# First two tiles in one dense order, conv taken one tile sooner, last remainders on VectorE, bf16 casts of the norm last

## The diff under test

In the start, the odd squares move from GpSimd to VectorE, and so does the split of the first half unit; VectorE's bf16 casts come behind all its low parts; TensorE takes the high products of both first tiles and then both remainders, with seven warm-up products instead of five and one more behind the first product of each of the first two k. The taps of the first group are loaded ahead of weight unit 2, and ScalarE splits unit 2 behind the first sigmoid. In the loop, VectorE takes the conv of pair m-1 in turn m, not m+1. In the norm, the casts to CB follow all CL. In the last down projection, VectorE makes both halves of LO, ScalarE splits a unit ahead of the squares of the tile before, and the output is multiplied in three wide pieces.

```diff
@@ -134,15 +134,13 @@
 HI_AT = [sum(NPIECES[:u]) for u in range(NU + 1)]
 PIECES = [(u, part) for u in range(NU) for part in range(NPIECES[u])]
 
-POOL_PIECES = [(u, part) for u, part in PIECES if (u, part) == (0, 0) or u >= U_DN1 + AHEAD and part == 1]
-DVE_PIECES = [piece for piece in PIECES if piece not in POOL_PIECES]
 FIRST = 2
-WARM, WARM_NORM = 5, 14
+WARM, WARM_NORM = 7, 12
 BANKS = 5
 HALF_BANKS = 3
 SQS = 3
 CH_ACT = 4
-Y_DVE = 5
+Y_PARTS = ((0, 3), (3, 6), (6, KT))
 ROOTS = (0, "layer norm", 1, 2, 3, 4)
 
...
@@ -486,9 +480,9 @@
             sp.dma_start(MASK[:, :], a["mask"]).then_inc(s_mask, 16)
             sp.dma_start(HS[:, :, 0:HIST], a["hist"]).then_inc(s_hist, 16)
             sp.dma_start(STF[:, :, :, :], a["state_ffn"]).then_inc(s_mask, 16)
-            load(2)
             load_taps(0)
             load_taps(1)
+            load(2)
             load(3)
             load_taps(2)
             for n in range(SETS, 2 * KT):
@@ -523,11 +517,10 @@
                 load(u)
             sp.wait_ge(s_c2, 2 * FT)
             sp.dma_start(a["gates"], GK[:, :, :, :]).then_inc(s_st_out, 16)
-            stores = 0
-            for ready, first, end in ((s_y, 0, 2), (s_y, 2, Y_DVE), (s_yp, Y_DVE, KT)):
-                sp.wait_ge(ready, end if ready is s_y else end - Y_DVE)
+            stores = len(Y_PARTS)
+            for i, (first, end) in enumerate(Y_PARTS):
+                sp.wait_ge(s_y, i + 1)
                 sp.dma_start(a["y"][:, first:end, :], Y[:, first:end, :]).then_inc(s_st_out, 16)
-                stores += 1
             sp.wait_ge(s_st_conv, 16 * 2)
             sp.wait_ge(s_st_out, 16 * (5 + stores))
...
@@ -613,7 +606,6 @@
                 square(KT + m, CONV[:, m, :])
 
             table(ACT.Sigmoid)
-            split_hi(U_PW1 + AHEAD)
             act.wait_ge(s_par, 16)
             for m in range(KT):
                 if m >= 1:
@@ -623,6 +615,8 @@
                     act.wait_ge(s_glu, m - 1)
                 F_(SG[:, m % 2, :], GA[:, m % 2, :], ACT.Sigmoid, bias=par(PB1 + KT + m)).then_inc(s_sig, 1)
                 phases(m)
+                if m == 0:
+                    split_hi(U_PW1 + AHEAD)
                 if m >= 1:
                     conv_columns(m - 1, 0)
                     conv_columns(m - 1, 1)
@@ -774,8 +768,9 @@
                 elif f < FT - 1:
                     split_hi(U_DN1 + f - (FT - 3), 0)
             mid_hi(1, FT - 1, MF1, MIDP[:, 0, FT - 1, :], MIDB1[:, FT - 1, :])
+            split_hi(U_DN1 + AHEAD)
             for m in range(KT):
-                split_hi(U_DN1 + m + AHEAD)
+                split_hi(U_DN1 + m + AHEAD + 1)
                 if m == KT - 1:
                     table(ACT.Sqrt)
...
@@ -829,25 +823,31 @@
             dve.wait_ge(s_gains, 16)
             for m in range(KT):
                 h_lo(0, m, m, 0)
+                if m % 2 == 1:
+                    v.tensor_tensor(square_at(m, NX), X[:, m, :], X[:, m, :], ALU.mult).then_inc(s_sqv, 1)
+            for m in range(KT):
                 h_bf16(m, 0)
+            split_lo(0, 0)
             split_lo(0, 1)
             token_scale(0, NX, False)
             for u in range(1, AHEAD):
                 split_lo(u, 0)
                 split_lo(u, 1)
-
             dve.wait_ge(s_par, 16)
-            dve.wait_ge(s_hist, 16)
-            taps = PAR[:, PTAP:PTAP + KT * CW].rearrange("p (m k) -> p m k", m=KT)
-            v.tensor_tensor(HTMP[:, :, :], HS[:, :, 0:HIST], taps[:, :, 0:HIST], ALU.mult).then_inc(s_own, 1)
-            dve.wait_ge(s_own, 1)
-            v.tensor_reduce(HSB[:, :], HTMP[:, :, :], AX, ALU.add).then_inc(s_own, 1)
-            dve.wait_ge(s_own, 2)
-            bias = PAR[:, PBDW:PBDW + KT]
-            v.tensor_copy(TAIL[:, :, 0:UNUSED], bias.unsqueeze(2).broadcast_to((P, KT, UNUSED)))
-            v.tensor_tensor(TAIL[:, :, UNUSED], HSB[:, :], bias, ALU.add).then_inc(s_hs, 1)
-            dve.wait_ge(s_hs, 1)
             dve.wait_ge(s_mask, 16 * 2)
+
+            def tail_begun():
+
+                dve.wait_ge(s_hist, 16)
+                taps = PAR[:, PTAP:PTAP + KT * CW].rearrange("p (m k) -> p m k", m=KT)
+                v.tensor_tensor(HTMP[:, :, :], HS[:, :, 0:HIST], taps[:, :, 0:HIST], ALU.mult).then_inc(s_own, 1)
+                dve.wait_ge(s_own, 1)
+                v.tensor_reduce(HSB[:, :], HTMP[:, :, :], AX, ALU.add).then_inc(s_own, 1)
+                dve.wait_ge(s_own, 2)
+                bias = PAR[:, PBDW:PBDW + KT]
+                v.tensor_copy(TAIL[:, :, 0:UNUSED], bias.unsqueeze(2).broadcast_to((P, KT, UNUSED)))
+                v.tensor_tensor(TAIL[:, :, UNUSED], HSB[:, :], bias, ALU.add).then_inc(s_hs, 1)
+                dve.wait_ge(s_hs, 1)
 
             taps_done = [0]
 
@@ -911,10 +911,6 @@
                 v.tensor_tensor(SUMQ[:, :], SUMQ[:, :] if m > 1 else square_at(KT, N0), square_at(KT + m, N0), ALU.add).then_inc(s_sqd, 1)
 
             for m in range(KT):
-                if m >= 2:
-                    take_conv(m - 2)
-                if m >= 3:
-                    add_conv(m - 2)
                 if m >= 4:
                     add_square_of(m - 3)
                 dve.wait_ge(s_mm, 2 * m + 1)
@@ -929,15 +925,18 @@
                 v.scalar_tensor_tensor(GLU[:, m, :], VA[:, m % 2, :], par(PB1 + m), SG[:, m % 2, :], ALU.add, ALU.mult).then_inc(s_glu0, 1)
                 dve.wait_ge(s_glu0, m + 1)
                 v.tensor_tensor(GLU[:, m, 0:HALO], GLU[:, m, 0:HALO], MASK[:, 0:HALO], ALU.mult).then_inc(s_glu, 1)
+                if m == 0:
+                    tail_begun()
                 if m == 2:
                     first_mean_taken()
                 if m >= 1:
                     taps_of(m - 1)
+                    take_conv(m - 1)
+                if m >= 2:
+                    add_conv(m - 1)
                 if m < KT - 1:
                     split_lo(U_PW1 + m + AHEAD, 0)
                     split_lo(U_PW1 + m + AHEAD, 1)
-            take_conv(KT - 2)
-            add_conv(KT - 2)
             add_square_of(KT - 3)
             dve.wait_ge(s_glu, KT)
...
@@ -970,7 +969,6 @@
                     v.tensor_copy(CH[:, m, :], CS[:, m % 2, 0:N0]).then_inc(s_hh, 1)
                     dve.wait_ge(s_hh, KT + m + 1)
                 v.tensor_tensor(CL[:, m, :], CS[:, m % 2, 0:N0], CH[:, m, :].bitcast(F32), ALU.subtract).then_inc(s_hl, 1)
-                v.tensor_copy(CB[:, m, :], CH[:, m, :].bitcast(F32)).then_inc(s_cb, 1)
 
             centre(0)
             dve.wait_ge(s_root, ROOTS.index("layer norm") + 1)
@@ -990,6 +988,8 @@
             divide(3)
             for m in range(5, KT):
                 parts_of(m)
+            for m in range(KT):
+                v.tensor_copy(CB[:, m, :], CH[:, m, :].bitcast(F32)).then_inc(s_cb, 1)
 
             def take_pw2(m):
                 residual(TILE0[U_PW2] + m, m, m, C0, par(PB2 + m))
@@ -1243,6 +1243,7 @@
             split_lo(U_DN1 + 1, 1)
             for m in range(KT):
                 split_lo(U_DN1 + m + AHEAD, 0)
+                split_lo(U_DN1 + m + AHEAD, 1)
 
                 t = TILE0[U_DN1] + m
                 dve.wait_ge(s_mm, t + 1)
@@ -1253,8 +1254,9 @@
             dve.wait_ge(s_res, 4 * KT)
             token_scale(4, N3, False)
             dve.wait_ge(s_yg, KT)
-            for m in range(Y_DVE):
-                v.tensor_tensor(Y[:, m, :], Y[:, m, :], RS[:, 0, 0:N3], ALU.mult).then_inc(s_y, 1)
+            for first, end in Y_PARTS:
+                y = Y[:, first:end, :]
+                v.tensor_tensor(y, y, RS[:, 0, 0:N3].unsqueeze(1).broadcast_to((P, end - first, N3)), ALU.mult).then_inc(s_y, 1)
 
         @block.gpsimd
         def _(pool):
@@ -1273,18 +1275,6 @@
                     g.tensor_tensor(SQA[:, 0:w], SQ[:, (n - 1) % SQS, 0:w] if m == 1 else SQA[:, 0:w], SQ[:, n % SQS, 0:w],
                                     ALU.add).then_inc(s_sqa, 1)
 
-            def split_lo(u, part):
-                lo, hi = pieces(u)[part]
-                pool.wait_ge(s_hi, HI_AT[u] + part + 1)
-                g.tensor_tensor(LO[:, u % PARTS, lo:hi], raw_unit(u)[:, lo:hi], HI[:, u % PARTS, lo:hi].bitcast(F32),
-                                ALU.subtract).then_inc(s_lop, 1)
-
-
-            for m in range(1, KT, 2):
-                if m == KT // 2 + 1:
-                    split_lo(0, 0)
-                pool.wait_ge(s_x[m // 2], 16)
-                g.tensor_tensor(square_at(m, NX), X[:, m, :], X[:, m, :], ALU.mult).then_inc(s_sqp, 1)
             pool.wait_ge(s_mu, 1)
             for m in range(KT // 2, KT):
                 g.tensor_tensor(CONV[:, m, :], CONV[:, m, :], MU[:, :], ALU.subtract).then_inc(s_pcentred, 1)
@@ -1355,16 +1345,7 @@
             pool.wait_ge(s_st_out, 16 * 4)
             pool.wait_ge(s_mm, TILE0[U_IN1])
             gate_steps(1, N2, G1, T11, T21, SL1)
-            for m, u in enumerate(range(U_DN1 + AHEAD, NU)):
-                split_lo(u, 1)
-                if m >= 2:
-                    add_squares(5, N3, m - 1, m)
```

(60 more changed lines are left out.)

## The program it belongs to

```python
def _trunk(x, ...):                       # two layers; a prompt (1 x 1024) and a sample (8 x 1) share the weights
    h = _rmsnorm(x, norm_mix[0])          # conv module, D_MODEL = 1024
    a = h @ w_pw1 + b_pw1                 # 1024 -> 2048: the first two tiles are the first of these
    glu = a[..., :D] * sigmoid(a[..., D:])
    c = silu(_layernorm(causal_dwconv(concat([hist, glu]), w_dw, b_dw), ln_g, ln_b))   # width 31
    x = x + c @ w_pw2 + b_pw2
    x = x + conv_ffn(_rmsnorm(x, norm_ffn[0]))      # 1024 -> 2 x 2816, conv of width 3, silu gate, 2816 -> 1024
    x = x + sliding_window_attention(_rmsnorm(x, norm_mix[1]))
    x = x + conv_ffn(_rmsnorm(x, norm_ffn[1]))      # its last product is the last down projection
    y = _rmsnorm(x, norm_final)
```

## Baseline

| | |
|---|---|
| median of 3 runs | 531.23 us (531.0 to 531.73) |
| profiled execution, time and span | 534.43 us, 532.6 us |
| busy: PE, DVE, ACT, POOL | 504.4, 387.5, 320.0, 163.8 us |
| PE busy, granted clock, 10 to 15 us | 2.96 of 5 us, 0.66 |
| the same, 15 to 20 us | 3.59 of 5 us, 0.50 |
| the same, 20 to 25 us | 5.00 of 5 us, 0.82 |
| DVE busy, 60 to 70, 80 to 90 and 90 to 100 us | 8.81, 8.86, 8.79 of 10 us |
| first product of tiles 1 to 7 of the last down projection starts at | 492.96, 496.97, 501.00, 505.02, 509.27, 514.26, 519.24 us; the last tile ends at 524.4 us |
| one split of 128x1408 on DVE with GpSimd idle, at 487.16 us | 1.61 us |
| final products with RS: DVE x5, POOL x3 | 1.81 us, 1.41 us |

### Profiler output for the unedited kernel

One profiled execution on the slowest core, in us unless ns is written; L12 is line 12 of the kernel. 1 busy time (PEld: TensorE's weight loads), 2 busy tenths in 40 slices (PEclk: granted clock), 3 DMA queues, 4 the chain that ended last, 5 costly groups with the idle time before them and its releaser, 6 DMA issues.

```text
span 532.6 us, 11453 instructions; the slowest of 8 cores (527.1 to 532.6 us)
## 1 busy us (share of the span) xinstructions
PE 504.4 (95%) x4254; PEld 472.1 (89%) x4254; DVE 387.5 (73%) x782; ACT 320.0 (60%) x706; POOL 163.8 (31%) x251
## 2 busy tenths in 40 slices
PE   5899999989999999999999999999899999997983
PEld 3798999978989999999999999998788999997983
DVE  1779998868988876767773865458857888888663
ACT  3664544546567877767773643502766777777662
POOL 1200000002214644444450110222322444444794
PEclk9699999989999999999999999999999999998997
DMA  7997787790476655446665452277504999999901
GB/s 160 307 284 199 208 241 221 239 290 30 108 158 229 223 186 213 173 170 216 259 219 216 162 184 80 61 253 214 135 1 153 306 336 340 346 328 340 358 38 41
DMA packets 20465, 109.47 MB, mean 206 GB/s; under 512 B 4434, under 2 KB 6994, under 8 KB 9786
## 3 DMA queue, kind: packets, MB, share of 16 engines
q1 hardware_dynamic: 20410, 108.74, 63.7%
HBM read 107.29 MB, written 1.45 MB: 204 GB/s over the span
## 4 chain that ended last, share of the span: by engine, by line
PE 58%; DVE 11%; POOL 9%; issue 9%; DMA 5%; SPq 3%; ACT 3%; DVEq 0%; POOLq 0%; ACTq 0%
PE PS L1390 15%; PE PS L1392 14%; PE PS L1406 14%; PE PS L1474 6%; POOL T L1314 3%; DMA RAW<-in_w_pw 3%; PE PS L1592 2%; DVE LO L796 2%; POOL LO L1279 2%; PE PS L1678 2%; ACT HI L552 2%; DMA TAPS<-in_w_taps 2%; POOL SL L1303 2%; DVE HP L801 1%; POOL SQA L1273 1%
## 5 line engine op out<-in xcount | busy, mean ns | idle before, releaser
L796 DVE TENSOR_TENSOR LO<-RAW,HI 128x1024 bf16<-128x1024 f32 (+1 forms) x113 | 149.3, 1338 | 20.5 <-ACT HI L552 19.8
L552 ACT ACTIVATE HI<-RAW 128x1024 fp32r<-128x1024 f32 (+1 forms) x117 | 129.5, 1128 | 15.9 <-PE PS L1406 14.9
L1390 PE MATMUL PS<-HP,HI 128*128 128x260 f32 (+2 forms) x504 | 133.6, 298 | 0.0
L1392 PE MATMUL PS<-HP,HI 128*128 128x260 f32 (+2 forms) x504 | 127.5, 287 | 0.0
L1390 PEld LDWEIGHTS PS<-HP,HI 128*128 128x128 f32 x504 | 95.0, 188 | 1.0
L1392 PEld LDWEIGHTS PS<-HP,HI 128*128 128x128 f32 x504 | 94.9, 188 | 0.1
L1406 PE MATMUL PS<-HB,LO 128*128 128x260 bf16 (+2 forms) x504 | 68.3, 278 | 0.0
L1303 POOL TENSOR_TENSOR SL<-SL,RS 128x260 f32<-128x260 f32 (+1 forms) x44 | 38.6, 877 | 51.6 <-ACT SL L683 51.6
L1406 PEld LDWEIGHTS PS<-HB,LO 128*128 128x128 bf16 x504 | 44.2, 97 | 9.9
L1314 POOL TENSOR_TENSOR T<-T 128x262 f32<-128x262 f32 (+1 forms) x44 | 41.2, 936 | 34.9 <-ACT T L674 34.9
L1474 PE MATMUL PS<-XP,TAPS 128*128 128x130 f32 x372 | 44.6, 281 | 2.2 <-DMA TAPS<-in_w_taps 2.2
(11 more groups left out here) (204 smaller groups left out, 973.9 us busy)
## 6 DMA issues: line engine op xcount, KB each, us to landing
RAW<-in_w_in SPq DMA_DIRECT2D x39, 1024.0 KB, 8.0
RAW<-in_w_dn SPq DMA_DIRECT2D x15, 1408.0 KB, 7.2
RAW<-in_w_pw SPq DMA_DIRECT2D x11, 1024.0 KB, 10.0
TAPS<-in_w_taps SPq DMA_DIRECT2D x14, 704.0 KB, 7.2
XRAW<-in_w_in SPq DMA_DIRECT2D x5, 1024.0 KB, 8.6
RAW<-in_w_q SPq DMA_DIRECT2D x4, 1024.0 KB, 6.3
RAW<-in_w_o SPq DMA_DIRECT2D x3, 1024.0 KB, 6.1
TAPS<-in_w_taps SPq DMA_DIRECT2D x2, 1024.0 KB, 8.1
```

Source lines behind the costliest of these rows:

```text
L552: F_(HI[:, u % PARTS, lo:hi], raw_unit(u)[:, lo:hi], ACT.Copy).then_inc(s_hi, 1)
L796: v.tensor_tensor(LO[:, u % PARTS, lo:hi], raw_unit(u)[:, lo:hi], HI[:, u % PARTS, lo:hi].bitcast(F32), ALU.subtract).then_inc(s_lo, 1)
L1390: mm(out, HI[:, u % PARTS, w], hi[:, k, c:], start=k == 0, stop=False)
L1392: mm(out, HI[:, u % PARTS, w], lo[:, k, c:], start=False, stop=False)
```

## Timing with the edit

Run time went down by 1.0%.

The changed kernel takes 526.61 us (median; 525.53 to 526.97), the kernel before 531.32 us measured beside it: 4.7 us between the medians, and a ratio of 0.9896, 95% interval 0.9879 to 0.9913 (the ratio alone would be 5.5 us). The forecast of 524.5 us was 2.1 us too low; its range held the time. The span of the profiled core falls from 532.6 to 523.7 us, but that execution of before was a long one (534.43 us). The medians of the eight cores, 528.6 and 522.4 us, are the better pair.

What follows compares the result with a forecast made beforehand. PE is busy for 504.4 of the 532.6 us span, so time comes only where it waits or is slowly clocked. Terms 2.6 + 1.1 + 2.6 + 0.4 = 6.7 us; 531.2 - 6.7 = 524.5 us, range 522.5 to 528.0.

Steps and rivals of the forecast that it cites:

- The last down projection: Last down projection: tiles paced at 5.0 us by GpSimd; excess 3.3 us, contention may keep 0.7, gain 2.6 us.
- The output products and the tail: Kernel's end: three wide output products in place of five, beside three on GpSimd, gain 0.4 us.
- The norm: Layer norm: VectorE is the pace; seven 0.21 us casts leave the path, 1.4 us; counted gain 1.1 us.
- The start: First two tiles: second ends 3 to 3.7 us sooner, not all kept; first mean and counted gain about 2.6 us.
- The cap: Start: ScalarE takes a weight unit landing at 34.35 us ahead of its second sigmoid, whatever PE does.
- forecast 6.7: Whole kernel: summed gain in us, 2.6 start, 1.1 norm, 2.6 last down projection, 0.4 output products.
- the conv loop neither gives nor costs: Conv loop, 50 to 110 us: PE fully busy, VectorE about 8.9 of 10; taking conv sooner changes nothing.
- The danger named for the other side: Conv loop: VectorE in take_conv idles 3.3 us a tile, 2.2 spare; six lose 1.1 each; about 533 us; slower 0.05.

## Afterwards

### Why the prediction held, and where its terms were off

The main cause of the measured 4.7 us (531.32 to 526.61) is the end of the kernel. With the last down projection and the output products changed alone the kernel took 526.67 us, ratio 0.9911, against 0.9896 for the whole change; their intervals overlap. The stages at the end explain 4.2 us of it. Two things make it up. VectorE makes both halves of a unit's remainders in 3.42 us, so that tiles stand 4.03 us apart (TensorE's own time), where GpSimd's split and squares had held the last ones 5.0 us apart: 38.3 us become 35.2. And the tail falls from 8.4 to 7.3 us. The second source is the start together with the earlier conv: alone 528.14 us, ratio 0.9946. Multiplied, the two ratios give 1.8 us more gain than both changes in one kernel (526.11 us, ratio 0.9891, with only the norm's casts as before); most of that lies within their intervals, and the rest is not explained.

- **The last down projection** was forecast at 2.6 us, 3.3 less 0.7 for contention. It gave 3.1. The mechanism was right and the allowance too large: two splits took 3.42 us beside GpSimd's squares, against 3.24 for two undisturbed ones of 1.62, which still fits under a tile's 4.03 us.
- **The output products and the tail** were forecast at 0.4 us and gave 1.1: 0.43 in the products (1.81 to 1.38 us), about 0.3 in the stores behind them, and 0.37 between ScalarE's root and VectorE's reciprocal. This last part also appears with only the start changed, where nothing at the end was touched, so it is no effect of the new end; what makes it is open. The forecast had no term for it, nor for the stores.
- **The norm** was forecast at 1.1 us. This step failed: it counted seven casts of 0.21 us as if VectorE alone paced the norm. But VectorE already waited 0.62 us for ScalarE's Silu products ahead of the third low part, and with the casts gone it waits there for 0.83. The stretch shrank by 0.6 us, 0.3 came back later, and with the casts put back the kernel took 526.11 us, no measurable difference.
- **The start** was forecast at 2.6 us: the two tiles 3 to 3.7 us sooner, capped by a weight unit that lands at 34.35 us. The tiles end 3.8 us sooner in the median, the first mean starts 3.2 sooner and the conv loop ends 2.4 sooner. These lengths are good to about a microsecond: with the end changed alone, where the start is that of before, the mean and the loop's end also came 1.0 us sooner. The cap is shown: with ScalarE's and VectorE's splits of the two late units moved behind the second sigmoid and GLU, the mean starts 2.0 us sooner again and the kernel takes 524.14 us.
- **What the sum left out** is what TensorE's wait at that cap costs. It idles up to 3.1 us ahead of the mean, and on the core that idles longest the granted clock falls to 0.50, so that the next conv takes 7.57 us where 5.08 is normal: 2.5 us. With the start changed alone, all eight cores stand there, the conv takes 6.5 to 7.5 us on all of them, and the kernel takes 533.30 us, slower than before. In the changed kernel it is one core of eight, and the next slowest core, at full clock, is only 0.3 us faster (523.4 against 523.7).
- **That the cores move apart** was no term either, and most of the 2.1 us by which the forecast was too low lies here. Over all executions counted here the median core falls from 528.1 to 521.7 us, 6.4 us and near the forecast 6.7, but the time, which the slowest core sets, by 4.7. The lowered clock does not make this gap: with the two late units moved, where no core is slowed, the median core falls by 8.7 us and the time by 7.3. The cores lose time at different places, such as up to 2.0 us for a load of taps in the last turn of the conv loop; what makes the spread wider than before is open. That the median core comes so near 6.7 is partly luck: the end brought 1.2 us more than forecast, norm and start less.
- **That the conv loop neither gives nor costs** held for its period (a turn of 11.24 us before and after; 64.4 us from tile 3 to its end before, 64.2 after, medians of the cores). But the sentence judged the move too narrowly: without it the dense start loses 5.2 us (533.30 against 528.14), because CONV of pair 0 then stands behind a 2.35 us split. The danger named for the other side, that VectorE stands waiting for TensorE's conv, did not come. Its price was also misread: VectorE's 8.9 us are busy time out of 10 us, so about 1.2 us are spare in a turn of 11.24, not 2.2.

### What to carry to other kernels

When a stage is made denser, follow the engine to its next wait: what it gains there is idle time, and idle time on TensorE can cost more than the stage gained, since the products behind it may run at half clock. Here two edits that look independent, a denser start and an earlier conv, gave +0.33% for the first alone and -0.54% for both. Before a helper engine is relieved, look for who paces next; and where eight cores set one time, sum the terms for the slowest of them, not for the median.

### What the runs showed that I had not expected

- The extra warm-up products keep the clock up in the start on three cores of eight (1.00 from 10 to 20 us; 0.59 to 0.73 on all eight without them) and bring no time: with them out, the mean starts at 42.4 instead of 42.2 us and the kernel took 524.74 us, against 526.61. A core that is early only idles longer.
- With the norm's casts put back, a wait of 2.2 us ahead of the mean was enough to lower the clock on one core (the next 44 products took 6.73 us), while one of 3.03 us on another core of the same execution was followed by a conv at full speed. With start and conv alone, 1.96 us was enough (6.47 us for the 44 products) and 2.50 us on another core was not (5.08). The length of the wait alone does not tell.
- VectorE's splits and GpSimd's operations do not slow each other evenly. In the kernel before, GpSimd's split of a half unit runs from 514.63 to 517.84 us and its sum of squares from 517.81 to 519.65; VectorE's split of the other half stands across the two:

```profile
516.82 2.51 DVE L796 TENSOR_TENSOR LO<-RAW,HI 128x1408 bf16<-128x1408 f32 x1 [1.95 <-ACT HI L552]
```

The split that takes 1.61 us alone begins 1.0 us before GpSimd's ends and takes 0.9 us more; GpSimd's sum, 0.47 us alone, takes 1.84 and ends about 0.3 us after VectorE's split. The Trainium skill, "SBUF — State Buffer", section "SBUF: two separate sides", describes this as an exclusive lock on a shared pair of ports: whoever starts first holds it for the whole instruction. The trace agrees, with these numbers: each of the two operations that started second is longer by about the time for which the first was still running.
